# Expert blocks as a list of jobs, each with its own pass over the weights, in straight code

## What was changed

The route stage now also makes a list of up to 15 jobs, each one block of one expert, with its expert (`job_e`) and its block (`job_b`). The expert stage is written out for 15 jobs in straight code, of which the first eight always run and the others stand behind a branch on the number of jobs. Every job streams its expert's weights and splits them anew, so an expert with two blocks has its weights loaded and split twice. The code for extra blocks goes. The gather of the next job's rows is made in the sixth of the seven chunks, ahead of its gate product, and into the other of two buffers (`j % 2`), where before it was made in the seventh, ahead of the down product, into one buffer; the job after the last one is gathered too. ScalarE's silu stands behind four of a chunk's last six splits, as it did for an expert of one block, and ahead of all six in a job's first chunk, as before. The diff is cut to what is new; lines that are taken away are shown only where they stand beside one.

```diff
+JOBS = 15
...
+                step(v.tensor_tensor(upto[:, :], running[:, :], S.slots[:, 1:N_EXP + 1], ALU.add))
+                step(v.tensor_copy(S.job_extra[:, :], more[0:1, :]))
+                step(v.tensor_scalar(more[:, :], more[:, :], 1.0, None, ALU.add))
+                each = S.slots[:, 0:JOBS + 1]
+                step(v.tensor_tensor(at_or_past[:, :, :], each.unsqueeze(2).broadcast_to([P, JOBS + 1, N_EXP]), over(upto[:, :], JOBS + 1), ALU.is_ge))
+                step(v.tensor_tensor(starts[:, :, :], at_or_past[:, :, :], over(more[:, :], JOBS + 1), ALU.mult))
+                step(v.tensor_reduce(job_e[:, :], at_or_past[:, :, :], AX_X, ALU.add))
+                step(v.tensor_reduce(job_b[:, :], starts[:, :, :], AX_X, ALU.add))
+                step(v.tensor_tensor(job_b[:, :], each, job_b[:, :], ALU.subtract))
+                step(v.tensor_scalar(S.job_e[:, :], job_e[0:1, :], float(N_EXP - 1), None, ALU.min))
+                step(v.tensor_scalar(S.job_b[:, :], job_b[0:1, :], float(NT - 1), None, ALU.min))
+                step(v.tensor_copy(S.job_at[:, 1:N_EXP + 1], running[0:1, :]))
+                step(v.memset(S.job_at[:, 0:1], 0))
 
 
...
+        def count(eng):
+            return eng.value_load(S.job_at[0:1, N_EXP:N_EXP + 1], min_val=0, max_val=JOBS - N_EXP) + N_EXP
+
+        def expert_of(eng, j):
+            return eng.value_load(S.job_e[0:1, j:j + 1], min_val=0, max_val=N_EXP - 1)
+
+        def each_job(eng, n, j=0):
+
+            if j < N_EXP:
+                yield j
+                yield from each_job(eng, n, j + 1)
+            elif j < JOBS:
+                with eng.If(n > j):
+                    yield j
+                    yield from each_job(eng, n, j + 1)
                     eng.nop()
 
...
+                def down_of(e, c, s12):
                     for half in range(2):
                         room(s12, 4 + half)
+                        ew.load_down(sp, e, c, half, 4 + half)
+
+                def stream(e, at):
+                    for c in range(1, NCH):
+                        gate_up(e, c, at + PIECES * c)
+                        down_of(e, c - 1, at + PIECES * c)
+
+                for e in range(N_EXP):
+                    extra = sp.value_load(S.job_extra[0:1, e:e + 1], min_val=0, max_val=NT - 1)
+                    at = (sp.value_load(S.job_at[0:1, e:e + 1], min_val=0, max_val=JOBS - N_EXP) + e) * EACH
+                    with sp.If(extra > 0):
+                        with sp.Fori(0, extra) as b:
+                            now = at + b * EACH
+                            stream(e, now)
+                            gate_up(e, 0, now + EACH)
+                            down_of(e, NCH - 1, now + EACH)
+                    now = at + extra * EACH
+                    stream(e, now)
+                    if e < N_EXP - 1:
+                        gate_up(e + 1, 0, now + EACH)
+                        down_of(e, NCH - 1, now + EACH)
+                ended = now + EACH
                 for half in range(2):
+                    room(ended, half)
                     ew.load_down(sp, N_EXP - 1, NCH - 1, half, half)
 
                 load_rows(nc, sp, gb_in, g, bb, A.ln2_g[i, :], A.ln2_b[i, :])
                 ple_gate = A.ple_gate[i].rearrange("(k p) n -> p k n", p=P)
...
-                def main_gate_or_up(bk, j0, s12):
+                def main_gate_or_up(b, bk, j0, s12):
...
+                                last = mm(bank[:, YX + hh, q * P:(q + 1) * P], S.x[:, t, k * P:(k + 1) * P], pick[:, 0, t * P:(t + 1) * P], start=(t == 0), stop=(t == NT - 1))
+                        last.then_inc(gath_full, 1)
+
+                def row_info(j):
+                    pe.wait_ge(pick_ready, j + 1)
                     for t in range(NT):
...
+                        if c == NCH - 2:
+                            pe.wait_ge(info_ready, j + 1)
+                            row_info(j + 1)
+                            pe.wait_ge(g_lo, 2 * j + 2)
+                            gather()
+                        pe.wait_ge(silu_ready, s)
+                        if c == 0:
+                            pe.wait_ge(g_lo, 2 * j + 2)
+                        main_gate_or_up(j % 2, GB, 0, s12)
+                        pe.wait_ge(h_ready, s)
+                        main_gate_or_up(j % 2, UB, 4, s12)
+                        pe.wait_ge(t_lo, s + 1)
                         if c == 1:
+                            pe.wait_ge(y_taken, j + 1)
+                        main_down(8, s12, c == 1, c == 0)
+                        pe.wait_ge(h_ready, s + 1)
+                        turn().then_inc(t_full, 1)
+
+                pe.wait_ge(t_lo, n * NCH + 1)
+                main_down(0, n * EACH, False, True)
+                pe.wait_ge(info_ready, n + 1)
...
+                def gathered(j):
                     for hh in range(2):
...
+                n = count(act)
+                for j in each_job(act, n):
+                    for c in range(1 if j == 0 else 0, NCH):
+                        s = j * NCH + c
+                        s12, landed = PIECES * s, 16 * (s + 1)
+                        for q in range(6):
+                            high(q, s12, landed)
+                        if c == 1 and j:
+                            act.wait_ge(used, s12 + PARTS)
+                            act.wait_ge(y_written, j)
+                            act.wait_ge(info_ready, j)
+                            take_sum(row_gate[:, j - 1:j])
+                        turned(s)
+                        if c == NCH - 2:
+                            gathered(j + 1)
+                        for q in range(6, 12):
+                            if q == (6 if c == 0 else 10):
                                 silu(s12, 4)
+                            high(q, s12, landed)
+
+                s12 = n * EACH
+                for q in range(4):
+                    high(q, s12, n * (16 * NCH) + 16)
+                turned(n * NCH)
                 act.wait_ge(used, s12 + (PARTS + 4))
+                act.wait_ge(y_written, n)
+                act.wait_ge(info_ready, n)
+                take_sum(row_gate[:, bass.ds(n - 1, 1)])
...
+                n = count(pool)
+                for j in each_job(pool, n):
+                    pool.wait_ge(info_ready, j + 1)
+                    pool.wait_ge(y_taken, j + 2)
+                    pool.indirect_dma_start(rows, bass.IndirectOffsetOnAxis(ap=row_to[:, j:j + 1], axis=0), ysum[:, 0, :], None).then_inc(y_stored, 16)
+                    pool.wait_ge(y_stored, 16 * j + 16)
                     pool.sem_inc(y_written, 1)
                 pool.sem_inc(rows_done, 1)
...
                     for hh in range(2):
+                        dve.wait_ge(g_hi, 2 * j + hh + 1)
                         cols = slice(hh * HALF, (hh + 1) * HALF)
...
+                def one_hots(e, b):
                     place = lambda t: S.place[:, t, bass.ds(e, 1)] if not isinstance(e, int) else S.place[:, t, e:e + 1]
+                    numbers = S.slots[:, 0:P] if isinstance(b, int) else S.slots[:, bass.ds(b * P, P)]
                     for t in range(NT):
+                        last = ts(pick[:, 0, t * P:(t + 1) * P], numbers, place(t), None, ALU.is_equal)
                     last.then_inc(pick_ready, 1)
...
+                n = count(dve)
+                for j in each_job(dve, n):
+                    for c in range(1 if j == 0 else 0, NCH):
+                        s = j * NCH + c
+                        s12 = PIECES * s
+                        for q in range(6):
+                            low(q, s12)
+                        turned(s)
+                        if c == NCH - 3:
+                            e = expert_of(dve, j + 1)
+                            one_hots(e, dve.value_load(S.job_b[0:1, j + 1:j + 2], min_val=0, max_val=NT - 1))
                         if c == NCH - 2:
+                            row_info(j + 1, e)
+                            gathered(j + 1)
+                        for q in range(6, 10):
+                            low(q, s12)
+                        if c == 0:
+                            product(s + 1, s12, 8)
+                        low(10, s12)
+                        low(11, s12)
+                        if c:
+                            product(s + 1, s12, 8)
+
+                s12 = n * EACH
+                for q in range(4):
+                    low(q, s12)
+                turned(n * NCH)
 
```

More of the change, by code:

```diff
@@ L1971, in gate_up @@
                         for half in range(2):
[L1972 to L1988, removed]
+                            room(s12, 2 * which + half)
+                            ew.load_in(sp, which, e, c, half, 2 * which + half)
+                def down_of(e, c, s12):
                     for half in range(2):
                         room(s12, 4 + half)
-                        ew.load_down(sp, e, NCH - 1, half, 4 + half)
@@ L1998, in _ @@
                 ple_gate = A.ple_gate[i].rearrange("(k p) n -> p k n", p=P)
```

(187 more changed lines are left out.)

255 lines of the change are left out of this document (12 added, 243 removed).

## The program it belongs to

```python
def moe_swiglu(x, router, w_gate, w_up, w_down):      # x: 512 x 1024, 8 experts, width 3584
    logits = jnp.matmul(xt, router).astype(jnp.float32)
    top_logit, top_e = lax.top_k(logits, TOP_K)         # TOP_K = 2
    gates = jax.nn.softmax(top_logit, axis=-1)
    ...
    def expert_block(args):                             # one block of rows of one expert
        xb, e = args
        return (jax.nn.silu(xb @ w_gate[e]) * (xb @ w_up[e])) @ w_down[e]
    y_rows = lax.map(expert_block, (x_rows, block_e)).reshape(n_rows, d)
    y = jnp.zeros((n_tok, d), jnp.float32).at[row_tok].add(y_rows * row_gate[:, None])
# afterwards: x = LN(alpha * x + y); x = x + sigmoid(x @ ple_gate) * (p @ ple_proj)
```

## Where the time went without the edit

| | |
|---|---|
| median of three runs | 3010.91 us |
| profiled execution, its own time | 3008.74 us |
| span in the profile | 3006.7 us |
| mean granted TensorE clock | 0.912 of full speed |
| busy share of the span | TensorE 87%, weight load 69%, VectorE 54%, ScalarE 41%, GpSimd 3% |
| weights of the experts | 336 transfers of 1024 KB, 7.2 to 8.0 us each to landing |
| first and last gate or up product of the experts | 1520.2 and 2880.6 us |

### One profiled run, no edit

The page is one execution under the profiler, slowest core; times in us unless marked ns, Lnnn a source line. Parts: engine busy times, 40 slices in busy tenths (PEclk is TensorE's granted clock), DMA queues, the critical chain, the costliest instruction groups (busy, mean ns, idle before and its releaser), DMA issues. The chain is left out here.

```text
span 3006.7 us, 41688 instructions
## 1 busy us (share of the span) xinstructions
PE 2614.9 (87%) x15229; PEld 2071.9 (69%) x15230; DVE 1635.1 (54%) x1977; ACT 1237.1 (41%) x1536; POOL 75.3 (3%) x93
## 2 busy tenths in 40 slices
PE   5967796999998795779779899898999998989987
PEld 5855473788774684547468777787777787877765
DVE  3147764222334225765368778695545687835455
ACT  2243422222221224342057767584333576724341
POOL 2000000000000000000000000000000100000000
PEclk8976797999999897579789999999999999989998
DMA  3200102233320220010169888795554697844540
GB/s 104 75 24 1 57 12 75 77 98 99 112 99 14 76 84 1 1 57 17 57 253 337 306 329 327 276 380 217 184 189 170 226 389 267 334 161 170 194 175 31
DMA packets 250794, 455.21 MB, mean 151 GB/s; under 512 B 26874, under 2 KB 95702, under 8 KB 249942
## 3 DMA queue, kind: packets, MB, share of 16 engines
q1 hardware_dynamic: 239206, 444.43, 41.3%
q0 software_dynamic: 1440, 5.24, 0.4%
q10 hardware_dynamic: 9808, 1.11, 0.3%
HBM read 443.41 MB, written 7.34 MB: 150 GB/s over the span
## 5 line engine op out<-in xcount | busy, mean ns | idle before, releaser
L2469 DVE TENSOR_TENSOR experts_w_lo<-expert_raw,experts_w_hi 128x1024 fp32r<-128x1024 f32 x672 | 788.8, 1220 | 186.8 <-ACT experts_w_hi L2276 173.5
L2276 ACT ACTIVATE experts_w_hi<-expert_raw 128x1024 fp32r<-128x1024 f32 x672 | 691.2, 1057 | 344.5 <-PE bank L2028 328.2
L2026 PE MATMUL bank<-experts_w_hi,experts_xg_hi 128*128 128x512 f32 x1120 | 458.7, 410 | 76.0 <-DVE experts_w_lo L2469 44.8
L2028 PE MATMUL bank<-experts_w_hi,experts_xg_lo 128*128 128x512 f32 x1120 | 448.8, 401 | 12.1 <-issue 12.1
L2027 PE MATMUL bank<-experts_w_lo,experts_xg_hi 128*128 128x512 f32 x1120 | 449.0, 401 | 0.0
L2026 PEld LDWEIGHTS bank<-experts_w_hi,experts_xg_hi 128*128 128x128 f32 x1120 | 218.0, 195 | 135.0 <-DVE experts_w_lo L2469 52.7
L2028 PEld LDWEIGHTS bank<-experts_w_hi,experts_xg_lo 128*128 128x128 f32 x1120 | 218.1, 195 | 62.0 <-issue 14.2
L2027 PEld LDWEIGHTS bank<-experts_w_lo,experts_xg_hi 128*128 128x128 f32 x1120 | 218.4, 195 | 43.9
L2026 PE MATMUL bank<-experts_w_hi,experts_hT_hi 128*128 128x512 f32 x560 | 220.7, 394 | 3.7 <-DVE experts_hT_lo L2485 3.7
L2028 PE MATMUL bank<-experts_w_hi,experts_hT_lo 128*128 128x512 f32 x560 | 218.8, 391 | 0.0
L2027 PE MATMUL bank<-experts_w_lo,experts_hT_hi 128*128 128x512 f32 x560 | 218.6, 390 | 0.0
(11 more groups left out here) (468 smaller groups left out, 3638.1 us busy)
## 6 DMA issues: line engine op xcount, KB each, us to landing
expert_raw<-moe_w_gate_in SPq DMA_DIRECT2D x112, 1024.0 KB, 7.2
expert_raw<-moe_w_up_in SPq DMA_DIRECT2D x112, 1024.0 KB, 8.0
expert_raw<-moe_w_down_in SPq DMA_DIRECT2D x112, 1024.0 KB, 8.0
ahead<-w_in_in SPq DMA_DIRECT2D x22, 1024.0 KB, 5.1
dense_raw<-ffn_w_gate_in SPq DMA_DIRECT2D x22, 512.0 KB, 4.0
dense_raw<-ffn_w_up_in SPq DMA_DIRECT2D x22, 512.0 KB, 4.0
dense_raw<-ffn_w_down_in SPq DMA_DIRECT2D x22, 512.0 KB, 3.5
ahead<-w_out_in SPq DMA_DIRECT2D x8, 512.0 KB, 5.2
```

The costliest lines, as they stand in the source:

```text
L2026: mm(o, x_hi, w_hi[:, s, cols], start=start, stop=False)
L2028: return mm(o, x_lo, w_hi[:, s, cols], start=False, stop=stop)
L2276: f(w_hi[:, j % PARTS, :], raw[:, j // 2, (j % 2) * HP:(j % 2 + 1) * HP], ACT.Copy).then_inc(hi_ready, 1)
L2469: tt(w_lo[:, j % PARTS, :], raw[:, j // 2, (j % 2) * HP:(j % 2 + 1) * HP], w_hi[:, j % PARTS, :].bitcast(F32), ALU.subtract).then_inc(lo_r ...
```

## A guess before measuring

TensorE was taken to bound the expert stage: 70 x 16.7 = 1169, gathers 88, about 2 us a job and some start, 1285 against 1384 us; 99 saved, some 10 kept back, giving 2922 us, 80% range 2890 to 2970.

## Timing with the edit

The edit saved 3.9% of the run time.

The kernel after takes 2892.77 us (2890.27 to 2894.59), the kernel before 3009.11 us in the same comparison: 116.3 us less, ratio 0.9612, 95% interval 0.9595 to 0.9628. The span falls from 3006.7 to 2888.5 us.

What follows compares the result with a forecast made beforehand.

Steps and rivals of the forecast that it cites:

- Hidden weight work: Expert stage: two more weight passes, 88 MB, 168 high and 168 low parts, paced just under TensorE's 16.7 us per block-chunk.
- 10 us for pieces that land late: Expert stage: some 10 us of saving held back, since the weight stream runs above nine tenths of its rate.
- The hole's size: Between experts: 139.6 us from gather to gather where seven chunks and a gather need 125, so 14.6 us lost.
- The hole's cause: Between experts: 6.3 us lost in one wait for a low part behind the gather; early gathering should remove most.
- the stage's 88 us of idle time: Expert stage: 88 us idle before gate and up products, most of it claimed to be behind low parts.
- The way to slower: Expert stage: stream or VectorE refills no faster, holes return at ten jobs, kernel 3023 us; chance of slower 0.07.
- The sum: Expert stage: block-chunks 1169, gathers 88, about 2 us a job and some start: 1285 against 1384 us, 99 saved.
- term of 2 us per job: Expert stage: about 2 us added for each job beside its products and gather.
- gathers taken at 8 us: Expert stage: 11 gathers at 8 us each, 88 us in all, one of them an idle gather at the end.

Runs made afterwards that it cites:

- one near skip per job: Changed kernel plus one always-taken branch on TensorE at each job's end that skips only a nop: 2893.68 us.
- one far skip: Changed kernel plus one always-taken branch on TensorE at each job's end that skips 192 matmuls: 2898.95 us.

## Review

### Why the time fell, and where the prediction was right and wrong

**The cause.** The 116 us are the control flow of the expert loop. In the kernel before, each expert of one block but the first makes TensorE's queue take three branches to code far away: over the code for extra blocks (3.4 to 3.9 us), back to the loop's head (4.3 to 5.0 us), over the extra gather (3.6 to 6.2 us). The kernel before with only TensorE's control flow written out took 2915.4 us against 3010.5 us; with ScalarE's and VectorE's too it took 2889.3 us, what the changed kernel takes (2892.8 us). In both of these runs the weights are shared as before and the gather is late. The other way round, three skips in a row over 192 products each, added to the changed kernel at each job's end on TensorE, brought the holes back: 3019.5 us.

A taken branch took TensorE's queue 0.2 us over one nop and up to 4.6 us over 192 products. While each of the five such skips of 4.1 to 4.6 us stood, one packet of 16 KB moved on the instruction queue q8, and none did during the four skips of 0.3 to 0.4 us. The totals of the instruction queues say the same (packets, MB, share). First the kernel before, then the same with TensorE's flow alone written out:

```profile
q8 instruction: 200, 3.28, 0.5%
...
q14 instruction: 140, 1.15, 0.1%
```

```profile
q8 instruction: 121, 1.98, 0.3%
q14 instruction: 140, 1.15, 0.1%
```

With ScalarE's and VectorE's flow written out too, q8 stays at 121 packets and q14 falls:

```profile
q14 instruction: 48, 0.39, 0.0%
```

So q8 goes with TensorE's branches, q14 with those of the two others. The changed kernel has:

```profile
q8 instruction: 124, 2.03, 0.3%
...
q14 instruction: 66, 0.54, 0.1%
```

With one near skip per job added to it q8 has 124 packets, with one far skip 138, with three far skips 168.

The Trainium skill, "Runtime: NRT & Kernel Launch", section "Instruction fetch mechanics", says that a taken branch whose target isn't in the current window of instructions "forces a DMA fetch of the target page before execution can continue". The records agree: the long branches have the fetch, the short ones don't.

**Hidden weight work: right.** The prediction said that two more passes over the weights, 88 MB, and 168 more pieces to split fit under TensorE's 16.7 us per chunk. In the changed kernel TensorE waited 2.7 us in all for low parts ahead of its gate and up products, with VectorE busy up to 48.1 of 50 us. It kept back 10 us for pieces that land late; nothing of that came.

**The hole's size: right to about 1 us.** It took 14.6 us per one-block expert as lost, from 139.6 us between gathers against 125 that the work needs. A job now takes 126.2 us, so 13.4 us went.

**The hole's cause: wrong.** It put the hole down to a wait for a low part behind the gather, and looked for the cure in gathering a chunk earlier with full buffers; code without loops was named only beside it, with no price of its own. With the gather put back late the changed kernel took 2889.8 us: its place is worth nothing. The row that it read names a low part as what TensorE waited for in its 6.3 us; but VectorE's timeline in the kernel before has:

```profile
1792.51 6.90 DVE L2469 TENSOR_TENSOR experts_w_lo<-expert_raw,experts_w_hi 128x1024 fp32r<-128x1024 f32 x6
```

The first of these six was finished 1.2 us later, 5.5 us before TensorE went on. TensorE's queue stood in a branch of 4731 ns from 1793.2 us. The prediction also read most of the stage's 88 us of idle time as standing behind low parts. It was 44.8 us, half of it; 33 us had no releaser that the profile shows, 12.1 us ahead of the high x low products and 21.0 us here (total us, times, longest, kernel before, 1500 to 2900 us):

```profile
PE bank L2026 <- issue: 21.0, 7, 6.1
```

Two of these seven are holes at expert boundaries, of 6.1 and 5.9 us, alike to the one of 6.3 us that is put down to a low part. That was the sign to look into TensorE's own queue.

**What was luck.** The forecast of 2922 us, with a range of 2890 to 2970, held 2892.8 us, near its lower end. The forecast priced the hole as measured, and a hole has the same size whatever makes it. The change closed it only because it also wrote the loop out; that the forecast came out within its range was luck to that extent. The early gather, to which it gave the credit, brought nothing.

**The way to slower: not met.** It feared that the stream or VectorE would refill no faster than before and bring the holes back at each of ten jobs, 3023 us. Neither did: the 2.7 us above are all that TensorE waited for the pieces' low parts. The run with three far skips per job came near that time, 3019.5 us, by branches alone.

**The sum.** The prediction added up a saving of 99 us, 89 with the 10 us that it kept back for late pieces, against 116 measured. Its term of 2 us per job beside products and gather came out as 2.1 (126.2 - 116.7 - 7.4, where 116.7 is seven chunks). Not needed were the 10 us kept back and 7 us from gathers taken at 8 us instead of 7.4. The other 10 us lie outside the products: they begin 4.6 us earlier in the trace, and from the last one to the end of the span it is 121 us, where it was 126 us. The first of these is scatter as far as the traces tell, as the start lies between 1515.1 and 1523.9 us in the eight traces of this case; the second was not looked into.

**Half clock behind a hole.** It is part of each hole's price. Behind the 6.3 us of idle the kernel before ran at the granted clock 0.50 (the level of 1.2 GHz), 11 products in 4.8 us, and then at 1.00 (2.4 GHz), 13 in 2.8 us, as these windows of its trace show:

```profile
1799.20:1804.00 4.80, 4.78 (x11) 3.80 (x12) 0.81 (x2) 0.00 (x0) 0.00 (x0) 0.50 1.05 387
1804.40:1807.20 2.80, 2.80 (x13) 2.07 (x11) 0.00 (x0) 0.00 (x0) 0.00 (x0) 1.00 0.24 86
```

The stretch from 1512 to 2783 us had a granted clock of 0.96 in the kernel before, against 1.00 after. The stretch of the gate and up products became 108 us shorter, from 1360 to 1252 us, though it holds one gather of 7 us more. Idle time ahead of these products fell by 85 us (88.1 to 3.3); what is left of the 108 us, 23, and the 7 us of the gather are some 30 us, an estimate of what the products gained by the clock; the mean of one fell from 401 to 410 ns to 390 to 396 ns.

### What to carry to other kernels

Where a loop's body or a skipped branch holds hundreds of instructions of one engine, look up the branch lines among the queue's own records, and doubt a releaser that had been done long before its waiter moved. One far branch can mostly hide behind work that the queue has already issued (3.5 us of it here). Two in a row left TensorE idle for 6.3 us in the kernel before, and three in a row for 6.9 to 14.4 us in the changed kernel. Where another engine has room, writing blocks out as equal jobs with repeated weight work can be a cheap way to lose the branches; in this kernel the branches, not the sharing, were the cost. The count of packets on the instruction queues is a quick sign: 200 before, 124 after on TensorE's.

### What the runs showed that I had not expected

- A taken branch on TensorE's queue took 0.2 us over a nop, and 0.3 to 4.6 us over 192 products, by place: four of ten such skips took 0.34 to 0.44 us, five took 4.1 to 4.6 us, one 1.8 us. The amount of code skipped does not alone tell whether a skip is long; what does, no run here shows.
- The price is not additive: one far skip per job cost 5.3 us over ten jobs, three in a row 127 us, though each of the three takes the queue about as long (4.9 us in the median against 4.1 to 4.6 us of the long ones).
- ScalarE and VectorE recorded their branch back to the loop's head as 50 and 63 ns, and the stop shows only as a gap of 6.0 and 5.1 us before the next instruction. Taking these away on top of TensorE's gave another 26 us, 2915.4 to 2889.3 us.
- Still in the changed kernel is one far branch, over the jobs that aren't run: a record of 6.0 us on TensorE's queue, from 2770.6 us. TensorE is idle for 5.3 us until 2779.6 us, but the last thing it waits for is VectorE's low part of the hidden rows, written at 2779.5 us, after the branch is over. In the kernel before with all three engines' flow written out the idle time at this place is 3.4 us, so some 2 us may be what the far branches cost here; no run tried it.
